# Eight of twelve sums of weight rows on GpSimd, and six places for the weights through the Fourier stage

### What does this kernel compute?

```python
def fourier_mix(h):
    B, L, D = h.shape
    hg = h.astype(F32).reshape(B, L, FNET_GROUPS, FNET_GROUP_DIM)   # 8 groups of 256 features
    return jnp.fft.fftn(hg, axes=(1, 3)).real.reshape(B, L, D).astype(h.dtype)

# in the block, for 256 tokens of 2048 features:
y_lat = fourier_mix(h_lat) @ fnet_w_out[slot]
x = x + g1 * rms_norm(y_lat, norm_g[i, 1])
x = x + g2 * rms_norm(sqrelu_mlp(modulate(rms_norm(x, norm_g[i, 2]), sh2, sc2), w_mlp_in[i], w_mlp_out[i]), norm_g[i, 3])
```

### What was edited?

Eight of the twelve sums, those of units 4 to 11, leave VectorE's order of work. GpSimd takes them one after the other, each as soon as both halves of its unit have arrived, and counts on the same semaphore. `pq` and `mix` move to another part of SBUF; with that the wait ahead of the sixth unit's load goes, the units of the stage go round six places twice before the last four, and the first two units of the MLP use the fifth and sixth.

```diff
-FN_SLOTS = (0, 1, 2, 3, 4, 5, 0, 1, 2, 3, 0, 1, 4, 5, 2, 3)
-SLOT = [u % RAW for u in range(FN_H // 2)] + list(FN_SLOTS) + [u % RAW for u in range(ML_H // 2, END_H // 2)]
-assert ML_H // 2 - FN_H // 2 == len(FN_SLOTS)
-
-
-ADDED_AT = (0, 2, 6, 8, 10, 12, 16, 18)
+FN_SLOTS = (0, 1, 2, 3, 4, 5) * 2 + (0, 1, 2, 3) + (4, 5)
+SLOT = [u % RAW for u in range(FN_H // 2)] + list(FN_SLOTS) + [u % RAW for u in range(ML_H // 2 + 2, END_H // 2)]
+assert ML_H // 2 - FN_H // 2 == len(FN_SLOTS) - 2
...
-        pq = at("pq", [P, 2, 2, SEQ], 48)
-        mix = at("mix", [P, 2, 2, SEQ], 52)
+        pq = at("pq", [P, 2, 2, SEQ], A + 17)
+        mix = at("mix", [P, 2, 2, SEQ], A + 21)
...
                         sp.dma_start(zero_raw[32 * c:32 * c + 8, :], w_fnet.rearrange("(g r) n -> r g n", r=2 * P)[0]).then_inc(vec_in, 16)
-                    sp.wait_ge(f_lo, MIXED_N[3])
...
                         w = nc.gpsimd.tensor_tensor(zero_sum[:, g, :], AB[:, 2 * g, 0:P + 1], AB[:, 2 * g + 1, 0:P + 1], ALU.add)
                     w.then_inc(pow_set, 1)
+                    pool.wait_ge(both_added, 4)
+                    for i in range(4, 12):
+                        u = FN_H // 2 + i
+                        pool.wait_ge(raw_in[SLOT[u]], 16 * TURN[u])
+                        nc.gpsimd.tensor_tensor(raw[SLOT[u]][:, 0:1024], raw[SLOT[u]][:, 0:1024], raw[SLOT[u]][:, 1024:],
+                                                ALU.add).then_inc(both_added, 1)
...
             for s in range(32):
                 mod_added(FN_H + s)
-                if s in ADDED_AT:
-                    added(4 + ADDED_AT.index(s))
                 if s and FN_H + s + AHEAD < ML_H:
                     split_lo(dve, FN_H + s + AHEAD)
```

### What did one profiled run look like?

The page is one execution under the profiler, slowest core; times in us unless marked ns, Lnnn a source line. Parts: engine busy times, 40 slices in busy tenths (PEclk is TensorE's granted clock), DMA queues, the critical chain, the costliest instruction groups (busy, mean ns, idle before and its releaser), DMA issues.

```text
span 1660.0 us, 22308 instructions
## 1 busy us (share of the span) xinstructions
PE 1649.4 (99%) x8906; PEld 1424.6 (86%) x8906; DVE 1203.4 (72%) x1298; ACT 862.3 (52%) x1225; POOL 34.8 (2%) x53
## 2 busy tenths in 40 slices
PE   9999999999999999999999999999999999999998
PEld 8899888888889988888888788888888888888886
DVE  6888788888977877889779678776654555556655
ACT  7676656444656665644466654434444444434443
POOL 0000000000100000000030000000000000000000
PEclk9999999999999999999999999999999999999999
DMA  9698798999788878899677379887655665666553
GB/s 337 219 319 274 265 325 290 319 355 346 261 281 286 277 265 286 267 336 370 221 257 258 101 245 320 323 301 234 198 180 191 190 190 190 225 183 195 184 202 127
DMA packets 225495, 423.03 MB, mean 255 GB/s; under 512 B 10168, under 2 KB 93272, under 8 KB 223064
## 3 DMA queue, kind: packets, MB, share of 16 engines
q1 hardware_dynamic: 223312, 418.38, 74.4%
q10 hardware_dynamic: 2080, 3.22, 0.5%
HBM read 417.35 MB, written 14.70 MB: 260 GB/s over the span
## 4 chain that ended last, share of the span: by engine, by line
PE 91%; DVE 4%; issue 2%; ACT 2%; DMA 1%; SPq 0%; POOL 0%; POOLq 0%; ACTq 0%; DVEq 0%
PE banks L517 90%; DVE wlo L513 1%; DVE modacc L1320 1%; DMA modw<-in_w_mod 1%; ACT whi L506 1%; PE banks L1909 1%; PE banks L1871 0%; DMA raw<-w_back 0%; DVE otok L1239 0%; DVE H L1239 0%; DVE mix L1239 0%; ACT junk L830 0%; PE banks L1880 0%; DVE raw L1239 0%; DVE X L1281 0%
## 5 line engine op out<-in xcount | busy, mean ns | idle before, releaser
L513 DVE TENSOR_TENSOR wlo<-raw,whi 128x1024 fp32r<-128x1024 f32 (+2 forms) x561 | 663.7, 1190 | 349.7 <-ACT whi L506 347.3
L506 ACT ACTIVATE whi<-raw 128x1024 fp32r<-128x1024 f32 (+2 forms) x561 | 573.3, 1030 | 552.6 <-PE banks L517 506.8
L517 PE MATMUL banks<-H,whi 128*128 128x512 f32 x2048 | 659.6, 398 | 0.7 <-DVE H L1239 0.7
L517 PEld LDWEIGHTS banks<-H,wlo 128*128 128x128 f32 x2048 | 384.9, 188 | 88.4
L517 PE MATMUL banks<-whi,Y 128*128 128x512 f32 x1472 | 456.1, 390 | 0.2 <-DVE wlo L513 0.2
L517 PE MATMUL banks<-H,wlo 128*128 128x256 f32 x2048 | 402.7, 278 | 0.0
L517 PEld LDWEIGHTS banks<-whi,Y 128*128 128x128 f32 x1472 | 276.3, 188 | 58.8 <-issue 1.2
L517 PEld LDWEIGHTS banks<-H,whi 128*128 128x128 f32 x2048 | 317.2, 189 | 1.8 <-issue 0.8
L517 PE MATMUL banks<-wlo,Y 128*128 128x512 f32 x768 | 298.8, 389 | 0.0
L1320 DVE SCALAR_TENSOR_TENSOR modacc<-modw,cvx,modacc 128x1024 f32<-128x1024 f32 x188 | 240.6, 1280 | 16.2 <-DMA modw<-in_w_mod 15.8
L517 PEld LDWEIGHTS banks<-wlo,Y 128*128 128x128 f32 x768 | 144.2, 188 | 29.7
(11 more groups left out here) (261 smaller groups left out, 1381.7 us busy)
## 6 DMA issues: line engine op xcount, KB each, us to landing
modw<-in_w_mod SPq DMA_DIRECT2D x192, 512.0 KB, 6.7
raw<-in_w_in SPq DMA_DIRECT2D x72, 1024.0 KB, 6.4
raw<-in_w_mlp_in SPq DMA_DIRECT2D x64, 1024.0 KB, 5.6
raw<-in_w_mlp_out SPq DMA_DIRECT2D x64, 1024.0 KB, 5.1
raw<-in_w_o SPq DMA_DIRECT2D x32, 1024.0 KB, 7.4
w_back<-in_w_fnet SPq DMA_DIRECT2D x32, 256.0 KB
raw<-in_w_fnet SPq DMA_DIRECT2D x16, 512.0 KB, 6.6
raw<-w_back SPq DMA_DIRECT2D x16, 512.0 KB, 7.8
```

What stands on the lines that cost most here:

```text
L506: nc.scalar.activation(hi_part(step, n), raw[SLOT[u]][:, (step % 2) * n:(step % 2) * n + n], ACT.Copy).then_inc(hi_ready, 1)
L513: nc.vector.tensor_tensor(wlo[SLOT[u]][:, part], raw[SLOT[u]][:, part], hi_part(step, n).bitcast(F32), ALU.subtract).then_inc(lo_ready, 1)
L517: return nc.tensor.matmul(o, a, b, start=start, stop=stop, skip_group_check=True)
```

### What were the times without the change?

| | us |
|---|---|
| median of 3 runs (1661.48 to 1662.66) | 1662.57 |
| the profiled execution | 1661.89, span 1660.0 |
| TensorE busy | 1649.4 (99%) |
| VectorE busy | 1203.4 (72%) |
| ScalarE busy | 862.3 (52%) |
| GpSimd busy | 34.8 |
| the twelve sums of weight rows on VectorE, each | 1.22 |

### Did it help?

The edit hardly moved the run time (+0.41%).

The kernel became slower: 1669.54 us median of 5 runs (1666.86 to 1670.56) against 1662.00 of 5 runs before (1661.48 to 1662.66), ratio 1.0041 with a 95% interval of 1.0030 to 1.0052. The profiled execution took 1670.56 us, its span 1668.8.

A forecast was written before the change was run, and what follows sets the result against it. TensorE was taken as the bound, VectorE nearly full; losing the 1.03 us wait alone gave 1661.5, but eight sums cost VectorE 6.2 us net, TensorE waiting 5 to 8. Predicted 1668.0 us, 8 in 10 within 1662.0 to 1674.0.

The forecast's parts named there:

- What bounds the stage: Where the change acts: TensorE bounds, lacking only 1.03 us of 870 to 880; VectorE is nearly full, 9.97 of 10 us.
- The price of a block: VectorE beside a GpSimd sum: 0.25 us at 129 columns grows to about 2.0 at 1,024, against 1.22 saved.
- GpSimd's own time: For each moved 1,024-column sum: 0.19 + 0.27 x 1022/127 = 2.4 us.
- Where the blocks fall: Two on the mixing at 855 to 862 us; six where VectorE then needs 4.9 us per unit against TensorE's 4.1.
- The size: TensorE waits some 5 to 8 us in sum and loses the 1.03 gain; 1668.0 us predicted for the kernel.
- The 1.03 us wait at the sixth unit's late load: TensorE's wait in 870 to 880 us would go if nothing else happened, giving 1661.5 us.
- The way to the other side: Blocks land in VectorE's idle gaps, its lead of three halves swallows the rest: not slower, about 1662; no separate chance given.
- The new order of loads: Follow-up rival for the stage's loads: their new order costs, 1667 to 1670 us with places alone; no chance given.
- late sums: Follow-up rival: GpSimd's slow sums come late and splits wait; 1660.5 to 1662 us with unread sums; no chance given.

### Why was the prediction right, and where it was too small?

The main cause: while GpSimd adds two operands from SBUF, VectorE's instructions that work on SBUF stand still, about 2.1 us for each sum, and a sum that stays on VectorE takes 1.22. So moving a sum takes more of VectorE's time than it gives back, and VectorE's low halves are what TensorE waits for. The numbers that show it: with eight GpSimd sums of data that nobody reads, and the real ones left out, the kernel took 1667.59 us against 1662.09 before; with zeros written in their place for 2.25 us each, it took 1661.08.

- **What bounds the stage.** I held that TensorE does and that VectorE is nearly full, so that VectorE's time counts as soon as it grows. So it was: TensorE waited 5.6 us in 860 to 900, all for low halves, where it had waited 1.03. VectorE was full in 870 to 880 us only, though, 9.97 of 10; in 860 to 870 and 890 to 900 it was busy 7.64 and 7.61, and those gaps took up most of one block only.
- **The price of a block.** It was worked out from a 129-column sum beside a split, 0.25 us, to 2.0 us for 1024 columns. Measured: 2.09 us on a subtraction that takes 2.28 alone, and 2.2 on the longest split. The forecast was that eight sums cost VectorE 6.2 us net of what they save, and its busy time rose from 1203.4 to 1209.6 us, by 6.2. That it agrees so closely is part luck: seven blocks were 2.1 to 2.2 us, and the eighth fell while VectorE waited for ScalarE and cost 0.6. GpSimd's own time, forecast as 2.4 us, was 2.39 where nothing stood in its way, and up to 3.4 where it had to wait for VectorE first.
- **What the skill says of it.** The Trainium skill, "SBUF — State Buffer", section "SBUF: two separate sides", has the pair of SBUF ports that VectorE and GpSimd share as an exclusive lock: a VectorE instruction with two SBUF inputs and a GpSimd instruction that reads SBUF exclude each other for the whole of the instruction. The traces here agree: 2.1 to 2.2 us beside reading sums, nothing beside zeros, and nothing for additions with one operand in PSUM.
- **Where the blocks fall.** I counted the two beside the mixing, which delay ScalarE's next high halves, and the six after it, which bring VectorE's work to 4.9 us a unit against TensorE's 4.1. The holds are in the trace at both places, but the six later ones carry nearly all of the loss: with only the sums of units 4 and 5 on GpSimd the kernel took 1663.16 us (ratio 1.0006, 0.9996 to 1.0015, so not clear of no change), with only those of units 6 to 11 there 1667.94, against 1662.04 before.
- **The size.** The forecast was 5 to 8 us of waiting and 1668.0; the waits in 860 to 900 us were 5.6 and the median was 1669.54, 1.5 more than forecast, where the runs of the change lie 3.7 us apart. One term is missing from the sum, TensorE's clock: in the profiled execution, after a wait of 2.45 us, eight matmuls started 0.43 us apart instead of 0.23, 1.6 us more. It is not shown to be what the median lacks: that execution took 1670.56 us at a mean granted clock of 0.999, the one at the median, 1669.54, shows 1.000, and with the sums moved and the places as before the kernel lost 5.8 us with the granted clock at 1.00 all through the stage of its trace.
- **The 1.03 us wait at the sixth unit's late load.** With the places changed and all sums on VectorE it was gone from the trace, but the time, 1661.66 us (ratio 0.9997, 0.9987 to 1.0006), doesn't show a gain. In that trace the stage's product with the weights took 1.3 us less, 50.70 against 51.99, and a wait of 0.96 us for GpSimd stood in the transforms ahead of it. I had taken 1661.5 for it, and the runs can't tell that from no change.
- **The way to the other side.** That VectorE's lead of three halves would swallow the blocks did not happen: six of the sums ran within 30 us, and where four stood back to back, in the kernel with units 4 and 5 back on VectorE, TensorE waited 5.0 us at once.
- **What wasn't the cause.** The new order of loads (with the places changed and all sums on VectorE there was no difference), and, for the most part, late sums: with nobody waiting for them 5.5 us were still lost. Up to 1.5 us of the time of the product with the weights, 58.75 with the change against 57.23 with nobody waiting, may be lateness.

About 0.3 us of the product's 6.8 stays unassigned, and so does the difference of 1.7 us between the whole change and the sums alone in the old places, 1669.54 and 1667.84: the runs of either lie over 3 us apart.

### What carries over to other kernels?

Before moving an elementwise instruction from VectorE to GpSimd, price what it takes from VectorE: look in the trace for any GpSimd instruction that reads SBUF beside VectorE's and read how much both are lengthened. Here a 129-column sum that cost a split 0.25 us was enough to forecast that a 1024-column sum costs more (2.1 us) than the 1.22 us it saves. In these runs GpSimd cost VectorE nothing where it only wrote SBUF (eight fills with zeros, 1661.08 us), and nothing where VectorE's instruction had an operand in PSUM. Where VectorE's lead over TensorE is short, look also at TensorE's clock after a wait: after one of 2.45 us it cost another 1.6.

### What did the runs show of the hardware that was not expected?

- A VectorE copy of four columns, SBUF to SBUF with a single input, was held as well: 2.40 us beside a GpSimd sum, 0.17 us without.
- The two engines take turns when both have work queued. With four sums back to back each took 3.35 us, about one VectorE instruction of waiting and 2.4 us of its own, and each held one VectorE instruction in turn.
- A single wait of 2.45 us between stretches of full work was followed by eight matmuls at the lower clock (one of 2.41 us, in the kernel that adds unread data, by a granted clock of 0.83 over 10 us as well), and one of 5.0 us by a stretch whose granted clock averaged 0.66 over 10 us. Waits of 1.5 and 1.7 us in the trace of the change, and of 1.7 us twice with the sums moved alone, were not followed by a lower clock.
